# Hybrid attention, mLSTM and expert layer: probabilities as the stationary operand, mixer gating inside the attention stage, output stage unrolled, whole down rows

**Trace summary.** How to read it: one execution, slowest core, us unless ns; L and a number is a source line. 1 busy time by engine, 2 the same in 40 slices (tenths; PEclk the granted TensorE clock), 3 DMA queues, 4 the chain that set the end, 5 groups by cost and what they waited for, 6 DMA issues and landing times. The chain is left out here.

```text
span 3027.9 us, 38446 instructions
## 1 busy us (share of the span) xinstructions
PE 2776.0 (92%) x12628; PEld 2027.3 (67%) x12628; DVE 2213.0 (73%) x2320; ACT 1548.2 (51%) x1494; POOL 257.8 (9%) x214
## 2 busy tenths in 40 slices
PE   4999859699999796699999999999999999999993
PEld 2666549355555343588888888878888888888882
DVE  1111266445453686799999999999999999999995
ACT  1222112123333111477777777777777777777774
POOL 0000000000000000011111111111111111111110
PEclk7999969799999897899999999999999999999997
DMA  7122000200000313366438589969766966669993
GB/s 292 63 76 69 29 0 0 75 6 4 6 0 1 115 62 133 127 205 206 157 98 297 194 310 377 378 225 345 233 208 212 378 212 212 212 231 358 377 350 134
DMA packets 254953, 527.31 MB, mean 174 GB/s; under 512 B 26689, under 2 KB 26946, under 8 KB 252770
## 3 DMA queue, kind: packets, MB, share of 16 engines
q1 hardware_dynamic: 238112, 475.58, 43.4%
q0 software_dynamic: 13968, 50.86, 7.1%
q10 hardware_dynamic: 2834, 0.36, 0.1%
HBM read 487.92 MB, written 38.81 MB: 174 GB/s over the span
## 5 line engine op out<-in xcount | busy, mean ns | idle before, releaser
L1875 DVE TENSOR_TENSOR wl<-w,wh 128x2048 fp32r<-128x2048 f32 x580 | 1301.1, 2283 | 27.1 <-ACT wh L1823 21.2
L1823 ACT ACTIVATE wh<-w 128x2048 fp32r<-128x2048 f32 x580 | 1111.0, 1916 | 291.2 <-PE PS L1737 291.2
L1737 PE MATMUL PS<-wh,xTh 128*128 128x512 f32 x1536 | 497.7, 405 | 4.0 <-DVE wl L1875 4.0
L1737 PE MATMUL PS<-wl,xTh 128*128 128x512 f32 x1536 | 475.2, 391 | 0.0
L1737 PE MATMUL PS<-wh,xTl 128*128 128x512 f32 x1536 | 474.5, 390 | 0.0
L1737 PEld LDWEIGHTS PS<-wh,xTh 128*128 128x128 f32 x1536 | 286.0, 189 | 68.1 <-DVE wl L1875 4.9
L1737 PEld LDWEIGHTS PS<-wl,xTh 128*128 128x128 f32 x1536 | 288.7, 188 | 61.6
L1737 PEld LDWEIGHTS PS<-wh,xTl 128*128 128x128 f32 x1536 | 288.7, 188 | 61.5
L1737 PE MATMUL PS<-wh,hTh 128*128 128x512 f32 x768 | 261.7, 422 | 0.0
L436 PE MATMUL PS<-w_in,hx 128*128 128x512 f32 (+5 forms) x768 | 249.6, 483 | 1.6 <-ACT hx L298 1.6
L1737 PE MATMUL PS<-wh,hTl 128*128 128x512 f32 x768 | 241.2, 395 | 0.0
(11 more groups left out here) (333 smaller groups left out, 2821.4 us busy)
## 6 DMA issues: line engine op xcount, KB each, us to landing
w<-in_w_gu_dram SPq DMA_DIRECT2D x512, 512.0 KB, 9.3
w<-in_w_down_dram SPq DMA_DIRECT2D x256, 512.0 KB, 9.5
later_wmod<-in_w_mod_dram SPq DMA_DIRECT2D x8, 2048.0 KB, 8.0
w_in<-in_w_in_dram SPq DMA_DIRECT2D x8, 1112.0 KB, 30.7
wmod<-in_w_mod_dram SPq DMA_DIRECT2D x8, 1024.0 KB, 13.5
x<-in_x_dram SPq DMA_DIRECT2D x8, 512.0 KB, 3.3
w_out<-in_w_out_dram SPq DMA_DIRECT2D x1, 4096.0 KB, 13.0
ox<-in_x_dram SPq DMA_DIRECT2D x8, 512.0 KB, 3.7
```

What stands on the lines that cost most here:

```text
L1737: mm = pe.matmul(PS[:, bank + g, :], op[:, k, :], ws[slot][:, kk, g, :], start=False, stop=(last and op is xs[1]))
L1823: act.activation(wh[c % SLOTS][:, :], w[c][:, :], ACT.Copy).then_inc(s_hi, 1)
L1875: dve.tensor_tensor(wl[c % SLOTS][:, :], w[c % NW][:, :], wh[c % SLOTS][:, :].bitcast(F32), ALU.subtract).then_inc(s_lo, 1)
```

**Timings so far.**

| | us |
|---|---|
| median of 3 runs | 3035.42 (3030.49 to 3035.45) |
| the profiled execution's own time | 3029.76 |
| its span | 3027.9 |
| attention phase, from the end of the mLSTM to the start of the output phase | about 542 to 996 |
| first scores of head 0 for its exponentials (TensorE) | 620.8 |
| last value product of head 7 ends | 993.6 |
| output projection, first to last matmul | 1008.5 to 1174.3 |
| mean granted clock over the span | 0.951 |

**Computes.**

```python
def attend(q_nope, q_rope, k_nope, k_rope, v):        # 8 heads, 1280 keys, v of 64
    s = einsum('bqhd,bkhd->bhqk', q_nope, k_nope) + einsum('bqhr,bkr->bhqk', q_rope, k_rope)
    p = softmax(s * MLA_SCALE, axis=-1)
    return einsum('bhqk,bkhd->bqhd', p, v)

def mlstm_out(h, o, m_norm_g):                         # 4 heads of 128
    h = h * rsqrt(mean(h * h, axis=-1, keepdims=True) + EPS)
    h = moveaxis(h, 1, 2).reshape(B, S, NH * DV) * m_norm_g
    return h * sigmoid(o)

out_x = concatenate([attn_x, mlstm_out(h_lat, px[6], m_norm_g)], axis=-1) @ w_out
x = x + g1 * out_x
h2 = modulate(rms_norm(x, norm2_g), sh2, sc2)
logits = h2 @ router_w + router_b                      # then 4 of 32 experts a token
y = (glu * sigmoid(1.702 * glu) * (lin + 1)) @ w_down[e] + b_down[e]
```

**Change tried.** In the attention, the matmul of probabilities and values has the probabilities as the stationary operand (four tiles of 128 queries) and the values, 65 columns with the row sum, as the moving one; the result lies by queries, and its copy and transposes go. The next head's queries are projected first and its keys later; the negated maxima are turned and handed over in two halves, through a PSUM bank of their own. For head 0 the value projections are spread between the scores. Each head's body also gates one of the eight mLSTM tiles in place, on VectorE and ScalarE. In the output phase this gating and the copy of both parts are gone, the transposes read the two tensors, the loop over the tiles is unrolled, the transposes of the next tile stand between the two halves of a projection, and the bias parts are made by GpSimd. The down weights of an expert are loaded with one DMA a chunk, in rows of 4 KB, instead of two with rows of 2 KB.

```diff
-    S0, T0, O0 = 0, 3, 6
+    S0, T0, O0, R0 = 0, 3, 6, 7
...
                 def body(h, j, more):
-                    if more:
-                        k_hi(h + 1, 1 - j)
-                    exps(h, 0, NT)
+                    exps(h, 0, 8)
                     if more:
                         q_hi(h + 1, 1 - j)
+                        k_hi(h + 1, 1 - j)
+                    exps(h, 8, NT)
+                    mixer_rstd(h)
+                    if more:
                         head_v(h + 1, 1 - j)
-                    exps(h, NT, NST)
+                    exps(h, NT, NT + 7)
                     if more:
-                        max_hi(h + 1, 1 - j)
+                        max_hi(h + 1, 1 - j, 0)
+                    exps(h, NT + 7, NST)
+                    if more:
+                        max_hi(h + 1, 1 - j, 1)
...
-                def values_out(h, half):
+                def output(h, half):
                     dve.wait_ge(s_pv, 2 * h + (half + 1))
-                    dve.tensor_copy(oT[:, :], PS[0:VH + 1, O0, :]).then_inc(s_ov, 1)
-                def output(h, half):
-                    dve.wait_ge(s_ot, 2 * h + (half + 1))
-                    o = PS[:, O0, 0:NQ // 2 * (VH + 1)].rearrange("p (t n) -> p t n", n=VH + 1)
-                    dve.reciprocal(rinv[:, half, :].unsqueeze(2), o[:, :, VH:VH + 1]).then_inc(s_rc, 1)
+                    dve.reciprocal(rinv[:, half, :].unsqueeze(2), outs[:, :, VH:VH + 1]).then_inc(s_rc, 1)
...
+                def mixer_square(h):
+                    c, x, o = Chain(dve, s_gc, 10 * h), row_tile(m.hsum, h), row_tile(m.og, h)
+                    dve.tensor_tensor(rtmp[:, :], x, x, ALU.mult).then_inc(s_gc, 1)
+                    dve.tensor_scalar(o, o, 1.0, None, ALU.add).then_inc(s_gc, 1)
+                    dve.wait_ge(s_gc, 10 * h + 2)
+                    c.n = 2
+                    c.done(dve.tensor_reduce(msv[:, 2, :], rtmp[:, :].rearrange("p (h n) -> p h n", h=MH), AX.X, ALU.add))
+                    dve.tensor_scalar(msv[:, 0, :], msv[:, 2, :], 1.0 / MV, EPS, ALU.mult, ALU.add).then_inc(s_gv, 1)
+                    dve.reciprocal(o, o).then_inc(s_gc, 1)
...
+                def mixer_gate(h):
...
+                    dve.wait_ge(s_gr, h + 1)
+                    c.done(dve.tensor_tensor(tmp, r, r, ALU.mult))
+                    c.done(dve.tensor_tensor(tmp, tmp, v, ALU.mult))
+                    c.done(dve.tensor_scalar(tmp, tmp, -0.5, 1.5, ALU.mult, ALU.add))
+                    c.done(dve.tensor_tensor(r, r, tmp, ALU.mult))
+                    x3 = x.rearrange("p (h n) -> p h n", h=MH)
+                    c.done(dve.tensor_tensor(x3, x3, r.rearrange("p (h o) -> p h o", o=1).to_broadcast([P, MH, MV]), ALU.mult))
+                    c.done(dve.tensor_tensor(x, x, o, ALU.mult))
...
                 def body(h, j, more):
-                    if more:
-                        k_lo(h + 1, 1 - j)
+                    max_lo(h, j, 1)
                     if not (isinstance(h, int) and h == 0):
                         output(h - 1, 1)
                     if more:
                         q_rope(h + 1)
                     if more and not (isinstance(h, int) and h + 2 == HEADS):
                         swap(h + 2, j)
+                    mixer_square(h)
                     if more:
+                        k_lo(h + 1, 1 - j)
                         maxima(h + 1, 0, 3)
-                    values_out(h, 0)
+                    output(h, 0)
                     if more:
                         maxima(h + 1, 3, 4)
-                    output(h, 0)
+                        q_lo(h + 1, 1 - j)
+                        maxima(h + 1, 4, 6)
+                        max_lo(h + 1, 1 - j, 0)
+                        maxima(h + 1, 6, 7)
+                    mixer_gate(h)
                     if more:
-                        maxima(h + 1, 4, NQ)
-                        q_lo(h + 1, 1 - j)
-                        max_lo(h + 1, 1 - j)
-                    values_out(h, 1)
+                        maxima(h + 1, 7, NQ)
...
+                def project_q(h, j):
+                    pe.wait_ge(s_rot, h + 1)
+                    if not (isinstance(h, int) and h == 0):
+                        pe.wait_ge(s_mx, h * NQ)
...
                 def project_k(h, j):
-                    pe.wait_ge(s_rot, h + 1)
+                    pe.wait_ge(s_qr, h + 1)
...
+                def max_rows(h, half):
+                    pe.wait_ge(s_mx, h * NQ + NQ // 2 * (half + 1))
+                    if half == 1 or not (isinstance(h, int) and h == 0):
+                        pe.wait_ge(s_nl, 2 * h + half)
+                    for q in range(NQ // 2):
+                        u = NQ // 2 * half + q
+                        tr = pe.matmul(PS[DQ:DQ + 1, R0, q * P:(q + 1) * P], negmax[:, u:u + 1], m.ident[:, :], start=True, stop=True)
...
+                    if n == 0:
+                        pe.wait_ge(s_ql, h + 1)
+                    if t == 0:
+                        pe.wait_ge(s_nl, 2 * h + (n // NT + 1))
...
-                    mm = pe.matmul(PS[0:VH + 1, O0, :], v[j][:, t, :], probT[:, t, :], start=(t == 0), stop=(t == NT - 1))
+                    for q in range(NQ // 2):
+                        mm = pe.matmul(outs[:, q, :], probT[:, t, q * P:(q + 1) * P], v[j][:, t, :],
+                                       start=(t == 0 and q == 0), stop=(t == NT - 1 and q == NQ // 2 - 1), skip_group_check=True)
...
-                def output_rows(h, half):
-                    pe.wait_ge(s_ov, 2 * h + (half + 1))
-                    for q in range(NQ // 2):
-                        tr = pe.transpose(PS[:, O0, q * (VH + 1):(q + 1) * (VH + 1)], oT[:, q * P:(q + 1) * P], m.ident[0:VH + 1, 0:VH + 1])
-                    tr.then_inc(s_ot, 1)
...
-                pe.wait_ge(s_kr, 1)
-                project_k(0, 0)
                 project_q(0, 0)
                 pe.wait_ge(s_wv, 16 * KVL // P)
-                for t in range(NT):
+                for t in range(3):
                     project_v(t)
+                project_k(0, 0)
+                project_v(3)
+                project_v(4)
+                pe.wait_ge(s_kr, 1)
                 for u in range(NQ):
                     scores(0, 0, u)
-                max_rows(0)
+                    if u < NT - 5:
+                        project_v(u + 5)
+                    if u == 5:
+                        max_rows(0, 0)
+                max_rows(0, 1)
                 pe.wait_ge(s_v, NT)
...
-                    pe.wait_ge(s_ql, h + 1)
-                    pe.wait_ge(s_nl, h + 1)
+                    if more:
+                        project_q(h + 1, 1 - j)
+                    for n in range(8):
+                        key_scores(h, j, n)
                     if more:
                         project_k(h + 1, 1 - j)
-                    if not (isinstance(h, int) and h == 0):
-                        output_rows(h - 1, 1)
-                    for n in range(NT // 2):
+                    for n in range(8, NT):
                         key_scores(h, j, n)
-                    if more:
-                        project_q(h + 1, 1 - j)
-                    for n in range(NT // 2, NT):
-                        key_scores(h, j, n)
                     todo = [(0, t) for t in range(NT)] + [(None, n) for n in range(NT, NST)] + [(1, t) for t in range(NT)]
-                    before = {4: 0, 6: 1, 8: 2, 10: 3, 13: 4, 16: 5, 19: 6, 21: 7}
+                    slot = {3: 0, 7: 1, 10: 2, 13: 3, 16: 4, 18: 5, 21: 6, 25: 7}
...
-                            max_rows(h + 1)
+                        if more and n in slot:
+                            scores(h + 1, 1 - j, slot[n])
+                        if more and n == 17:
+                            max_rows(h + 1, 0)
                         if half is None:
                             key_scores(h, j, which)
                         else:
                             weigh(h, j, half, which)
+                    if more:
+                        max_rows(h + 1, 1)
                 heads(pe, body)
-                output_rows(HEADS - 1, 1)
...
+            @block.gpsimd
+            def _(pool):
+                c = Chain(pool, s_bp)
...
+                for lo in range(0, 2 * FF + D, BC):
+                    cols = slice(lo, lo + BC)
+                    c.done(pool.tensor_copy(bhi[:, :], bias_f[:, cols]))
+                    c.done(pool.tensor_copy(m.bias3[0:32, cols], bhi[0:32, :]))
...
+                    c.done(pool.tensor_copy(m.bias3[64:96, cols], bias_f[64:96, cols]))
...
-                def pre(t, j, first):
-                    if not first:
-                        act.wait_ge(s_tc, t)
-                    act.activation(cat[j][:, 0:512], m.attn[:, t, :], ACT.Copy).then_inc(s_at, 1)
-                    act.wait_ge(s_mv, t + 1)
-                    act.activation(msln[:, :], msv[:, 0, :], ACT.Ln).then_inc(s_ca, 1)
-                    act.wait_ge(s_ca, t + 1)
```

(154 more changed lines are left out.)

123 lines of the change are left out of this document (61 added, 62 removed).

**Predicted.** It took TensorE to set the pace in the heads and expert loop, and to become the limit in the output phase. Heads +5, before head 0 -20, output phase -22 sum to -37: from 3035 to 2998 us, range 2975 to 3020.

**Outcome.** Change in run time: -1.5%.

The changed kernel takes 2987.28 us (median of 4 runs, 2982.97 to 2992.09) against 3035.15 us (4 runs, 3030.49 to 3035.45): ratio 0.9846, 95% interval 0.9824 to 0.9868, 48 us faster. The profiled execution took 2992.09 us and spans 2990.2 us.

What follows compares the result with a forecast made beforehand.

Steps and rivals of the forecast that it cites:

- Head 0, forecast -20: Before the first head, filling TensorE's gaps between the eight maxima with value projections shortens the stretch by about 20 us.
- Heads, forecast +5: In the eight heads, turned value products cost +11 us and the dropped transposes save 6 us: net +5 us.
- The turn: In the heads, probabilities as stationary operand make a key tile cost 0.94 us instead of 0.87: +11 us over 160.
- transposes of the result: In the heads, the transposes that go save 16 times about 0.4 us: -6 us.
- Gating hidden in the heads: Gating gives VectorE some 7 us more in each head, where it is half idle, so it costs nothing.
- Output phase, forecast -22: In the output phase, TensorE becomes the limit without gating and biases on VectorE: 15 us saved on tiles, 7 at the start.
- -15 forecast: From first to last projection, a tile takes 18.8 us against 20.7, saving 8 x 1.9 = 15 us.
- waits before the router: In each output tile, about 1 us of waiting for the copies between the h2 transposes and the router.
- Start of the output phase, forecast -7: At the start of the output phase, 7 us saved; TensorE had waited 9.7 us for the first gated tile.
- Down rows of 4 KB, forecast nothing: In the expert loop, held by TensorE with DMA hidden under it, the 4 KB down rows gain nothing.

**Why the prediction came out, and which of its reasons did not.**

**The cause.** The 48 us come from three places, cut at the same instructions of both traces (49.3 us by the traces): 23.1 us before head 0's first exponential (83.5 to 60.4), 20.7 us in the output phase (196.1 to 175.4), 5.5 us in the eight heads (373.9 to 368.4). In the first two TensorE had stood still for 1.6 to 3.6 us at a time behind VectorE, and its granted clock was low there (0.58 in the stretch of head 0's maxima, 0.87 in the output phase); the change put other matmuls into these gaps. Undoing that gives back 11.9 us before head 0 and 15.5 us in the output phase. The rest before head 0 is read from rows, and the gain in the heads has no cause that a run shows. The forecast had 37 us in all; the heads alone, where it had the sign wrong, are 10.5 us off.

**Head 0, forecast -20, measured -23.1.** The forecast laid all of it to the value projections that now stand between the scores, while VectorE takes the maxima. With them put ahead again the stretch grew by 11.9 us only (72.3 us), and the kernel took 2996.5 us instead of 2987.3. In that kernel five of the eight scores took 1.44 us behind an idle 1.58 us, at a granted clock of 0.69 over the stretch; with filled gaps they took 0.86 us. So the mechanism is right for half, and the size of the forecast, near the whole, is in part luck. For the other 11.2 us the traces show what went: TensorE starts 3.4 us sooner after the mLSTM (8.9 instead of 12.3 us), and its waits of 2.8 us for the keys' low part (each operand is split in a rounded high part and a low rest), 1.8 us for the queries' high part and 2.6 us for the last low part of the maxima are gone, against a new one of 0.7 us: 9.9 us. The sooner start is mainly VectorE's order again. Before, the weights of the queries were asked for behind the two position tables in one DMA queue, 0.87 us after the first table, but VectorE then set constants and made the keys' low part and touched these weights only 7.8 us after they were asked for; TensorE started after 8.2 us. In the changed kernel these weights come first on VectorE, and TensorE starts 5.8 us after they are asked for. No run undid these one by one.

**Heads, forecast +5, measured -5.5: the step that failed.** The forecast priced an instruction with the probabilities stationary at 0.117 us, from 16 router instructions in 1.87 us. That duration runs to the end of the last matmul (0.27 us for one), while the next instruction starts long before that end; the trace after shows 80 value instructions in 8.85 us from start to start, 0.111 us each. By starts, the old form cost (8.75 - 0.59) / 19 = 0.429 us an instruction, 0.859 us a key tile, the new one 8 x 0.111 = 0.885. The turn therefore costs 160 x 0.026 = 4 us and not 11. The same slip made the transposes of the result too dear: the forecast gave four of them 0.4 us, their duration, but they hold TensorE for 0.21 to 0.27 us, so 16 times that is about 4 us and not 6. The two terms cancel, and the forecast should have had nothing here. The Trainium skill says in TensorE: Matmul & The Clock Gate, section LDWEIGHTS (loading the stationary operand), that a load takes the number of columns over 1.2 in ns, whatever the rows, which makes an estimate of 107 ns for 128 columns; the 0.111 us agree, if the 65 columns of stream hide behind the load. With the values stationary again the heads took 372.3 us instead of 368.4, 49.33 us a head instead of 48.79, and all of that difference is a wait for the rotated queries, 0.95 us instead of 0.35. So the turn helps in this kernel only in that VectorE no longer copies the result out, an account that fits the rows but that no run tested by itself. The total did not resolve it (2986.1 us). The kernel before had a head of 49.30 us with no such wait, so, with the values stationary in both, the new order of projections and maxima takes some 0.9 us of TensorE's time out of a head and puts the wait of 0.95 us in; what it saves there was not isolated, and the cause of the 5.5 us stays open.

**Gating hidden in the heads: right.** With no gating in the heads they took 368.4 us, with it 368.4, though VectorE does 33 us more work in a window of 295 us. TensorE is busy 293 of them.

**Output phase, forecast -22, measured -20.7: right size, wrong reason.** The size is two misses that partly cancel: -15 forecast and -17.8 measured from first to last projection, -7 and -2.1 at the start. The forecast held that gating and biases on VectorE kept TensorE from being the limit. With both still away from VectorE, but TensorE's order of before, the stretch from first to last projection took 163.5 us against 165.8 before and 148.0 changed: the order, with its later wait for the residual, gives 15.5 us, and all the rest together (gating and biases off VectorE, the copy gone, the loop unrolled) 2.3. With the whole output phase of before it took 164.7 us. In the old order each projection waits for the residual of the tile before it, which VectorE can compute only after it has copied the transposes, and the next tile's transposes come last: 1.75 us idle in most tiles, 14.3 us in all, and the 32 matmuls of a projection take 15.4 to 16.9 us, where the changed kernel has 13.9 to 15.8 behind its first tile (granted clock 0.90 against 0.94 in the middle of the phase). With the transposes between the two halves of the projection, and a wait for the residual of two tiles back, this is gone, but which of the two counts was not tried. The waits before the router, 7.0 us in all (2.4 before), were forecast at 8 x 1. Conversely, with all the gating put back on VectorE in the output phase the time was 3042.7 us when a tile was gated two ahead, and 2996.5 us three ahead, with steady tiles exactly as long as without it (78.6 us for four). In these tiles load was not the point, place was: what stands on VectorE ahead of the instruction that TensorE needs is on TensorE's path. In the kernel with two tiles ahead TensorE waited 51.0 us for the gating, 5.2 us in most tiles, where 7.3 us of it stood ahead of the next transposes. The Trainium skill says the same of the queues: in TensorE: Matmul & The Clock Gate, section Architectural detail: the array is 16× 32×32, not 1× 128×128, VectorE's queue is strict first in, first out. The 51.0 us agree with it. Even so the gating is better off in the heads: three tiles ahead it still cost 9 us of time, by 14.9 us in the first tiles and the last projection.

**Start of the output phase, forecast -7, measured -2.1.** The wait for the first gated tile (9.7 us) went, and a DMA's wait stood behind it: the first projection waits 9.6 us for the router's weights, though it does not use them: the program waits for these weights ahead of all projections. No run moved this wait.

**Down rows of 4 KB, forecast nothing:** nothing measured. The experts took 1752.0 to 1753.4 us in six variants of the changed kernel, all with these rows, and 1751.4 before; no run took the rows out.

**What to carry to other kernels.**

Where one engine sets the pace, look first for its short waits behind an in-order partner, and for independent work of its own to put there; where the waits had lowered the clock it pays twice: before head 0 a step between two maxima went from 3.02 to 2.45 us with a projection in it. Before moving work off the partner, ask whether it stands ahead of the instruction that is waited for: against gating in the heads, the same gating cost 55 us two tiles ahead and 9 us three tiles ahead, no part of that in the steady tiles. And price an instruction by the distance of starts, since a group's duration runs to the end of its last one: by this the forecast made the turned products 0.006 us an instruction and the transposes 0.13 to 0.19 us a half too dear.

**What the runs showed of the hardware.**

- In the changed kernel the same 16 projection matmuls of an output tile take 7.0 us in the middle of the tile, at a granted clock of 1.00. Behind the router with its 0.9 us wait they take 8.6 to 8.8 us in four tiles, at 0.80 to 0.82, and 7.0 to 7.1 us in two. Where the clock fell it cost 1.6 to 1.8 us, more than the wait; what decides between the tiles is not shown.
- The first indirect store of the experts, shown here, took GpSimd 9.44 us in the profiled execution of the changed kernel, where the median is 2.85 us, while the weights' DMA kept the DMA engines 96% busy (1240 to 1280 us). VectorE waited 6.3 us for it and TensorE was idle 4.6 us. The timed runs of this kernel lie near 2983 and near 2992 us; this event and the 5 us by which the unchanged code before the attention varies are of that size, so differences under some 5 us were read from stretches of the traces and not from totals.

```profile
1241.99 9.44 POOL L1702 DMA_INDIRECT acc_dram<-hid,idxs  x1 [43.52 <-DVE hid L1911]
```
